# An eight-core decoder trunk: ScalarE's square roots ahead of its chunk copy, and tile 1's statistics and loads in another order

### Which function is being tuned?

```
h = RMSNorm(x)                                   # x: (16, 2048, 1024) float32
xa, ga, xb, gb, ma, mb = split(h @ W_in)         # 1024, 1024, 512, 512, 1024, 1024 columns
xa = causal_depthwise_conv4(xa)
a = exp(-8 * sigmoid(xa @ W_a + b_a) * softplus(-lam))      # block diagonal, 8 heads of 128
u = sqrt(1 - a*a) * sigmoid(xa @ W_x + b_x) * xa
ya = scan(h_t = a_t * h_{t-1} + u_t) * silu(ga)
yb = scale * (GroupLinear(causal window means(xb) - xb)) * silu(gb)
m  = sigmoid(ma) * (ya @ P_lru) + sigmoid(mb) * (yb @ P_pool)
x  = x + m @ W_out
x  = x + sigmoid(RMSNorm(x) @ W_pg) * (p @ W_pe)
out = RMSNorm(x)
```

### What does the change do?

Four things are put in another place; no computation is added or left out. In odd steps ScalarE takes the two roots first, ahead of the spread's copy and of the chunk's copy `xs`. Tile 1's four squares, one in each of steps 0 to 3, come two at a time in steps 1 and 2; its diagonal is formed in step 3 instead of 4, its spread is in step 4 instead of 5, and its eight norms are in steps 4, 5 and 6 (2, 3, 3) instead of 5, 6 and 7 (4, 2, 2). GpSimd queues the second group of weights (XB), and so all behind it, only when the sixth chunk of tile 0's x has landed. SyncE queues tile 1's rows, and what follows them, only when the XB weights have landed.

```diff
 def stats_step(t):
-    return 0 if t == 1 else 8 * (t - 1) - 2
-
-
-SQUARES = {stats_step(t) + h: 4 * t + h for t in range(1, NT) for h in range(4)}
-RSTD = {stats_step(t) + 4: t for t in range(1, NT)}
-SPREAD = {stats_step(t) + 5: t for t in range(1, NT)}
-NORMS = {5: [(1, i) for i in range(4)], 6: [(1, 4), (1, 5)], 7: [(1, 6), (1, 7)]}
+    return 8 * (t - 1) - 2
+
+SQUARES = {1: [4, 5], 2: [6, 7]}
+SQUARES.update({stats_step(t) + h: [4 * t + h] for t in range(2, NT) for h in range(4)})
+RSTD = {3: 1}
+RSTD.update({stats_step(t) + 4: t for t in range(2, NT)})
+SPREAD = {4: 1}
+SPREAD.update({stats_step(t) + 5: t for t in range(2, NT)})
+NORMS = {4: [(1, 0), (1, 1)], 5: [(1, i) for i in (2, 3, 4)], 6: [(1, i) for i in (5, 6, 7)]}
...
                 for i in range(8):
                     load_xT(0, i)
+                e.wait_ge(d_xb[0], 16)
                 for i in range(4, 8):
                     load_xin(i)
...
                 load_f(XA, d_xa[0])
+                e.wait_ge(d_xT0[5], 16)
                 load_f(XB, d_xb[0])
...
                 for q in range(LAST):
                     j, s = q // 8, q % 8
                     p, r, n, g = q - GLAG, q - RLAG, q - MLAG, q // 2
+                    if q % 2 == 1 and q >= 3 and q <= NQ + 1:
+                        for i in (q - 3, q - 2):
+                            e.wait_ge(p_cl, i + 1)
+                            e.activation(out=be[i % 3], in_=be[i % 3], func=AF.Sqrt, scale=-1.0, bias=1.0).then_inc(a_sq, 1)
                     if q in SPREAD:
                         spread(SPREAD[q])
                     if q < NQ:
...
                         e.activation(out=bx[q % 4], in_=bank[:], func=AF.Identity, scale=col(CW + 24 + s),
                                      bias=col(CB + s)).then_inc(a_c3, 1)
-                    if q % 2 == 1 and q >= 3 and q <= NQ + 1:
-                        for i in (q - 3, q - 2):
-                            e.wait_ge(p_cl, i + 1)
-                            e.activation(out=be[i % 3], in_=be[i % 3], func=AF.Sqrt, scale=-1.0, bias=1.0).then_inc(a_sq, 1)
...
-                    if q in SQUARES:
-                        square(SQUARES[q])
+                    for i in SQUARES.get(q, ()):
+                        square(i)
```

More of the change, by code:

```diff
@@ L363, in _ @@
                         store_wp(n + 2)
-                    if q in SQUARES and 8 <= SQUARES[q] < 4 * NT - 1:
-                        load_xin(SQUARES[q] + 1)
+                    for i in SQUARES.get(q, ()):
+                        if 8 <= i < 4 * NT - 1:
+                            load_xin(i + 1)
                     if j >= 1 and j + 1 < NT:
```

### What does the profiler show before the change?

One profiled execution on the slowest core, in us unless ns is written; L12 is line 12 of the kernel. 1 busy time (PEld: TensorE's weight loads), 2 busy tenths in 40 slices (PEclk: granted clock), 3 DMA queues, 4 the chain that ended last, 5 costly groups with the idle time before them and its releaser, 6 DMA issues.

```text
span 1130.5 us, 19290 instructions; the slowest of 8 cores (1115.3 to 1130.5 us)
## 1 busy us (share of the span) xinstructions
PE 1046.6 (93%) x4954; PEld 479.9 (42%) x4954; DVE 831.4 (74%) x1171; ACT 715.2 (63%) x1133; POOL 403.3 (36%) x642
## 2 busy tenths in 40 slices
PE   0865799998999999999999999999989999999994
PEld 0332344443444444444444444444434444444442
DVE  2578789876778987787886888678325777777775
ACT  2776877866777776787777777666113555455553
POOL 6254535432443342425344342342002333333331
PEclk9986999999999999999999999999999999999998
DMA  9997434546427341331232211111753555555542
GB/s 203 210 168 137 117 94 112 145 57 149 135 71 102 123 132 57 94 112 57 88 113 78 79 38 57 39 45 55 241 190 90 161 165 167 173 158 175 178 138 78
DMA packets 70332, 135.12 MB, mean 120 GB/s; under 512 B 6080, under 2 KB 34880, under 8 KB 69824
## 3 DMA queue, kind: packets, MB, share of 16 engines
q1 hardware_dynamic: 58256, 112.74, 31.4%
q0 software_dynamic: 11824, 21.11, 13.3%
q10 hardware_dynamic: 144, 0.04, 0.0%
HBM read 126.65 MB, written 33.03 MB: 141 GB/s over the span
## 4 chain that ended last, share of the span: by engine, by line
PE 66%; DVE 9%; issue 7%; DMA 7%; ACT 5%; POOL 3%; SPq 1%; DVEq 0%; ACTq 0%; POOLq 0%
PE ps L575 54%; PE qs L657 4%; DMA xT<-xT 4%; PE qs L671 4%; DVE xr L984 2%; DVE th L993 2%; ACT junk L825 2%; PE ps L612 2%; DMA thg<-xT 2%; DMA w_p<-scr_wp 1%; DVE xr L996 1%; POOL stat L440 1%; POOL stat L443 1%; PE qs L678 1%; SPq L339 1%
## 5 line engine op out<-in xcount | busy, mean ns | idle before, releaser
L575 PE MATMUL ps<-hT,w_f_sb 128*128 128x512 bf16 x1536 | 366.8, 389 | 12.3 <-DVE hT L843 11.8
L575 PEld LDWEIGHTS ps<-hT,w_f_sb 128*128 128x128 bf16 x1536 | 153.6, 100 | 205.0 <-issue 34.4
L575 PE MATMUL ps<-hT,w_m_sb 128*128 128x512 bf16 x1024 | 233.0, 380 | 4.8 <-DVE sgb L907 4.8
L882 DVE SCALAR_TENSOR_TENSOR bx<-xs,cst,bx 128x512 f32<-128x512 f32 x192 | 157.6, 821 | 10.5 <-ACT bx L742 9.7
L575 PEld LDWEIGHTS ps<-hT,w_m_sb 128*128 128x128 bf16 x1024 | 100.3, 98 | 126.6 <-issue 6.7
L527 POOL TENSOR_SCALAR be<-be 128x512 f32<-128x512 f32 x64 | 66.9, 1045 | 244.2 <-ACT be L770 237.0
L575 PE MATMUL ps<-ya,w_p 128*128 128x512 bf16 x512 | 122.4, 382 | 3.2 <-DMA w_p<-scr_wp 3.2
L671 PE MATMUL qs<-w_pg_sb,x1nT 128*128 128x512 bf16 x512 | 120.9, 379 | 2.6 <-ACT x1nT L813 2.6
L918 DVE SCALAR_TENSOR_TENSOR bx<-bx,be 128x512 f32<-128x512 f32 x64 | 44.8, 700 | 103.3 <-ACT be L747 103.3
L657 PE MATMUL qs<-w_out_sb,mI 128*128 128x512 bf16 x512 | 115.6, 379 | 1.9 <-DVE thb L891 1.4
L738 ACT ACTIVATE xs<-ps 128x512 f32<-128x512 f32 x64 | 38.2, 597 | 114.5 <-PE ps L575 114.5
(11 more groups left out here) (108 smaller groups left out, 1683.3 us busy)
## 6 DMA issues: line engine op xcount, KB each, us to landing
w_p<-scr_wp SPq DMA_DIRECT2D x56, 384.0 KB, 3.4
xr<-x SPq DMA_DIRECT2D x32, 512.0 KB, 4.4
y<-xr SPq DMA_DIRECT2D x32, 512.0 KB, 2.6
xT<-xT SPq DMA_DIRECT2D x56, 256.0 KB, 5.5
xin<-x SPq DMA_DIRECT2D x24, 512.0 KB, 4.1
m_scr<-mT SPq DMA_DIRECT2D x64, 128.0 KB, 1.7
mI<-m_scr SPq DMA_DIRECT2D x16, 512.0 KB, 5.4
w_f_sb<-w_in POOLq DMA_DIRECT2D x12, 512.0 KB, 43.9
```

Of the source, the lines that this page charges most:

```text
L575: ins = e.matmul(bank[:], lhsT=w[:, k, :], rhs=src[:, k, :], start=(k == 0), stop=(k == nk - 1))
L882: e.scalar_tensor_tensor(out=bx[q % 4], in0=xs[:, tap:tap + T], scalar=col(CW + tap * 8 + s), in1=bx[q % 4], op0=ALU.mult, op1=ALU.add).th ...
```

### How fast was the old version?

| | |
|---|---|
| time, median of 3 (lowest to highest) | 1130.34 us (1129.1 to 1131.08) |
| time of the profiled execution | 1132.09 us |
| its span, slowest core (all cores) | 1130.5 us (1115.3 to 1130.5) |
| TensorE (PE) matmuls, busy | 1046.6 us, 93% |
| VectorE (DVE), busy | 831.4 us, 74% |
| ScalarE (ACT), busy | 715.2 us, 63% |
| GpSimd (POOL), busy | 403.3 us, 36% |

### What happened to the run time?

Change in run time: -1.1%.

The changed kernel takes 1119.45 us (median of 4, 1118.41 to 1122.9) beside 1130.71 us for the kernel before: a ratio of 0.9893, 95% interval 0.9868 to 0.9917, or 11.3 us. Ratios are taken from undisturbed executions alone and are not the quotients of the medians, from which they differ a little. The cores' spans in the profiled execution go from 1115.3 to 1130.5 us down to 1109.1 to 1116.9 us.

What follows compares the result with a forecast made beforehand. TensorE was taken to bound the long middle, and a chain of waits the stretch before it, where the change acts. Gains of 6 + 3.6 + 6 + 1 = 16.6 us gave 1114.5 us, range 1106 to 1123.

Steps and rivals of the forecast that it cites:

- The direction and the place: Faster, chance 0.93, by shrinking waits in the chain from 28 to 108 us, where no one engine is full.
- The sum: Gains of 6 (start), 3.6 (diagonal), 6 (hT) and 1 (roots) make 16.6 us, lying on the path.
- The term for the start: Last chunk of tile 0's x reaches ScalarE near 15 us instead of 21.54, gaining 6 us.
- the reading of the start: From 28 to 108 us a chain of waits, not one full engine; VectorE and ScalarE busy 58 of 80 us each.
- The price of holding back weights: Weights held back in the start could arrive just late and eat 1 to 2 us.
- The wait for the diagonal: Tile 1's root mean square comes one step earlier, so TensorE's 3.64 us wait for the diagonal goes.
- The wait for hT: Norms finish in step 6 instead of 7, so most of the 8.68 us wait goes, counted as 6 us.
- The roots were put at 1 us in the start and at most 4.8 us in the middle: Roots before the chunk's copy: about 1 us gained in the start; gain or loss of at most 4.8 us in the middle.
- The picture of ScalarE filling idle time: In the start, roots run before the chunk's copy fill time in which ScalarE waits for TensorE, worth about 1 us.
- The way to slower: Roots delay copy, convolution and gate matmuls; 24 odd middle steps stalling TensorE 2.43 us each give 1172 us; slower, chance 0.04.

### Why was the prediction right, and which terms were off?

**The main cause.** The kernel became faster because TensorE waits less in the start and reaches its steady stretch earlier. Its first merge projection (step 11, the first use of the merge weights) starts at 130.3 us instead of 139.1 us on the mean of the 8 cores; its waits until then fall from 56.6 to 48.2 us. Two parts do this, and each does it alone. With only the holds on the loads the kernel took 1123.97 us beside 1133.14 (ratio 0.9923, interval 0.9895 to 0.995). With only tile 1's squares, diagonal and norms at their new steps it took 1127.53 us (0.9955, interval 0.9927 to 0.9983). In the traces TensorE's first wait falls from 24.0 to 18.6 us and its waits for hT (the normalized input of tile 1, which step 8 needs) fall from 11.7 to 3.1 us. The two parts add up at the first merge projection: 4.4 us earlier with the holds alone, 6.9 with tile 1's steps alone, 11.6 with both and the roots left behind the copy. The middle, in which TensorE is busy 558.19 of 560 us, takes none of it back in the changed kernel. With tile 1's steps alone a part does come back: TensorE's later waits for the pooled gate, which VectorE writes, are 4.7 us a core there instead of 2.2.

**The direction and the place** were right: a gain in the chain of waits before 150 us, lasting to the end. The time is inside the range of 1106 to 1123 us, 5 us above the predicted 1114.5. The sum was 16.6 us and the time shows 11.3. Counted at the first merge projection, the holds were put at 6 us and gave 4.4; tile 1's steps were put at 9.6 (3.6 for the diagonal and 6 for hT) and gave 7.2 on top of the holds; the roots were put at 1 us of gain and then cost 2.8. That leaves 8.8 us. About 2 us more came later (the cores' spans are 10.8 us shorter on the mean), where the sum had nothing, so a part of the nearness is luck.

**The term for the start was right.** It was put at 6 us, from 2.6 MB at 203 GB/s with the other weights out of the way. TensorE's first wait became 5.4 us shorter, of which 4.4 were left at the first merge projection with the holds alone. The part on what shares the engines holds: with the weights held, the last chunk of x is squared at 16.68 us instead of 21.54, and with the holds alone it is 18.24.

**What the reading of the start missed: in a part of it VectorE is a full engine.** The prediction took 28 to 108 us as a chain of waits without a full engine, because VectorE was busy 58 of 80 us. That mean hides the second half. Windows of core 7 of the kernel before, then of core 2 of the changed kernel (length, busy us of TensorE, its weight loads, VectorE, ScalarE and GpSimd, clock, DMA share, GB/s):

```profile
60.00:80.00 20.00, 13.30 (x53) 6.59 (x54) 11.64 (x18) 13.73 (x23) 13.12 (x19) 0.83 1.07 168
80.00:105.00 25.00, 13.77 (x47) 5.20 (x45) 24.02 (x32) 19.89 (x32) 12.22 (x15) 0.80 0.97 165
```

```profile
60.00:80.00 20.00, 13.29 (x54) 5.44 (x53) 19.19 (x27) 15.16 (x24) 9.86 (x13) 0.91 1.07 182
80.00:105.00 25.00, 19.06 (x68) 7.63 (x67) 24.85 (x33) 18.85 (x30) 13.68 (x16) 0.80 1.07 187
```

From 80 to 105 us VectorE was busy 24.0 of 25 us already. In the changed kernel it is busy 44 of 45 us from 60 to 105 us, on every core, and 43.6 with tile 1's steps alone. TensorE waits there for the convolved chunk, whose taps VectorE makes. So a shorter wait elsewhere in this stretch should come back as a longer wait for that chunk, as the waits below do. No run took work off VectorE there, so this limit is read from the traces and not tested.

**The price of holding back weights was put at 1 to 2 us; the traces show no more.** At first sight they do: TensorE waits for weights 4.6 us a core in the changed kernel, 9.7 us on core 1, and not at all up to the first merge projection in the kernel before. But two cores of the changed kernel, 2 and 4, wait for no weights, and their first merge projection starts at 130.2 and 131.0 us; cores 1 and 3, which wait 9.7 and 8.9 us, start it at 129.4 and 129.0. The cores without late weights wait for the convolved chunk instead, 22.4 and 24.1 us beside 16.8 and 16.2. In the three other kernels with both the holds and tile 1's new steps, the cores that wait less than 1 us for weights are ahead by 0.6 to 0.8 us on the mean. No run kept the holds and had the weights in time, so a small cost is not excluded.

Why weights come late can be read in the share of the DMA engines. Windows of core 1 of the kernel before, then of the changed kernel, with the same columns:

```profile
12.00:24.00 12.00, 0.23 (x1) 0.27 (x2) 3.44 (x5) 2.52 (x4) 7.93 (x12) 1.00 1.07 242
24.00:105.00 81.00, 56.95 (x195) 22.43 (x195) 55.54 (x77) 58.60 (x92) 32.26 (x50) 0.86 1.03 185
```

```profile
12.00:24.00 12.00, 2.25 (x3) 0.60 (x3) 4.56 (x7) 4.46 (x7) 8.15 (x13) 1.00 0.72 130
24.00:105.00 81.00, 58.78 (x233) 23.66 (x233) 67.21 (x93) 61.83 (x98) 47.70 (x70) 0.94 1.05 195
```

The holds leave a hole: from 12 to 24 us the share is 0.72 instead of 1.07, about 4 us of transfer (0.35 of 12 us), while GpSimd still issues loads that it used to issue in the first 20 us. Behind it the engines are full in both kernels, so the hole comes out at the end: from 100 to 110 us the share is 0.42 to 0.47 on the cores of the kernel before and 1.01 to 1.06 on those of the changed kernel. With the holds alone TensorE waits for weights only 0.3 us a core, with tile 1's steps alone not at all; the wait needs the holds and the faster chain. The times do not settle what it costs: the three parts alone give ratios whose product is 0.985, a gain of about 17 us, where the whole change gives 11.3 to 12.1 us, but these intervals are wide.

**The wait for the diagonal was counted as gone, 3.6 us; nothing of it was gained on the balance.** The 3.64 us stood on the slowest core alone; on the mean of the cores the wait for tile 1's diagonal was 2.4 us. It became 1.6 us, and the wait for tile 2's diagonal grew from 0.9 to 2.0 us. Together they are 3.3 us a core before and 3.6 us after. The growth is the roots': with the roots first in the start the two waits are 3.6 and 3.5 us (everywhere, or in steps 3 to 9 alone), with the roots behind the copy there 1.1 and 1.8 us.

**The wait for hT was counted at 6 of 8.68 us.** All of it went (8.6 us a core). What it hid came out: in the changed kernel TensorE's waits for the convolved chunk and for weights together rise from 17.2 to 22.8 us, and 3 us net are left of these waits. With tile 1's steps alone the waits for the convolved chunk rise to 21.0 us a core, and to 23.4 on cores 4 to 7 (cores 0 and 1 had a granted clock of 0.96 in that execution, and 16.2 us), so 2 to 5 us are left. That fits the full VectorE above. The count of 6 left something for it, but too little.

**The roots were put at 1 us in the start and at most 4.8 us in the middle.** In the start they lose: with the roots alone moved the first merge projection starts at 139.5 us, before at 139.1; in the changed kernel it starts at 130.3 us, and at 129.7 with the roots first in steps 3 to 9 alone, but at 127.5 with all roots put back and at 128.5 with those of steps 3 to 9 put back. The picture of ScalarE filling idle time was wrong there. From 28 to 108 us ScalarE is itself part of the chain, busy 65.14 of 80 us, and roots placed ahead of the copy push the copy back by as much as they bring VectorE's product forward: in step 9 the first tap of the convolution starts 3.7 us after the end of the convolved chunk of step 8 with the roots first, and 3.9 us after it with the roots put back. Behind the start they seem to gain: with the roots alone moved the kernel took 1129.43 us beside 1133.14 (0.9972, interval 0.9952 to 0.9992), although its start is not earlier. TensorE's later waits for the pooled gate are 2.2 us a core before and 1.5 with the roots alone moved, 1.0 in the changed kernel and 2.6 with the roots put back; where the rest of that gain lies the traces do not show. Whether the changed kernel would be better with the roots moved in the middle alone the times leave open (ratio 0.9898, interval 0.985 to 0.9946, beside 0.9893 for the whole change).

**The way to slower did not occur.** It had the late copy stall TensorE in every odd step of the middle, 58 us. TensorE is busy 558.19 of 560 us there, so the copy's delay is taken up by idle time of ScalarE and VectorE.

### What carries over to other kernels?

Holding back a load to let an urgent one through can leave the transfer engines partly idle; look at the DMA share right behind the hold. A new wait in a trace is not yet a loss: compare cores that have it with cores that do not, at the next point both must pass. When a long wait is removed from a chain, count what the other engines did during that wait, because their lateness becomes the next wait. And read the busy time of each engine in short windows: a mean of 58 of 80 us hid 25 us in which VectorE was full.

### What did the runs show of the hardware that was not expected?

VectorE needs more time for the same instructions when GpSimd's window sums fall on its taps and scan. In the middle (150 to 710 us) the mean tap goes from 817 to 917 ns and the scan from 1416 to 1586 ns in the changed kernel; with the roots put back they are 819 and 1416 ns, so the new order alone does it. The timeline of the changed kernel's core 2, first VectorE and then GpSimd:

```profile
70.17 1.27 DVE L889 SCALAR_TENSOR_TENSOR bx<-xs,cst,bx 128x512 f32<-128x512 f32 x1 [0.71 <-ACT bx L753]
71.36 2.08 DVE L936 TENSOR_TENSOR_SCAN be<-ba,carry,bx 128x512 f32<-128x512 f32 x1
...
82.11 1.28 DVE L936 TENSOR_TENSOR_SCAN be<-ba,carry,bx 128x512 f32<-128x512 f32 x1
```

```profile
69.83 1.06 POOL L521 TENSOR_TENSOR pb<-xbs 128x526 f32<-128x526 f32 x1
71.04 1.32 POOL L524 TENSOR_TENSOR pb<-pb 128x524 f32<-128x524 f32 x1
```

The scan that starts at 71.36 us beside a sum that runs until 72.36 takes 2.08 us; the one at 82.11 us, with no window sum beside it, takes 1.28. The Trainium skill, "SBUF — State Buffer", section "SBUF: two separate sides", says that a VectorE instruction with two inputs in SBUF and a GpSimd instruction that reads SBUF exclude each other for the whole instruction. The trace agrees: 72.36 us plus 1.28 us is 73.64, and the scan ends at 73.44. In the middle no cost shows, since VectorE had 109 us idle there; the longer instructions take 29 of them. From 60 to 105 us VectorE has hardly any idle time: there the 15 taps and 5 scans take 23.2 us on core 2 of the changed kernel and 21.2 on core 3 with the roots put back, while the five products that take in the roots take 1.1 us less. Whether that is a part of what the roots cost in the start was not tested.
